# Feed-forward tiles multiplied as three rounded products instead of one plain fp32 product

**Profile.** One profiled execution on the slowest core, in us unless ns is written; L12 is line 12 of the kernel. 1 busy time (PEld: TensorE's weight loads), 2 busy tenths in 40 slices (PEclk: granted clock), 3 DMA queues, 4 the chain that ended last, 5 costly groups with the idle time before them and its releaser, 6 DMA issues.

```text
span 996.7 us, 11358 instructions; the slowest of 8 cores (979.3 to 996.7 us)
## 1 busy us (share of the span) xinstructions
PE 834.0 (84%) x4256; PEld 720.1 (72%) x4256; DVE 610.4 (61%) x1003; ACT 309.8 (31%) x554; POOL 22.1 (2%) x45
## 2 busy tenths in 40 slices
PE   1992999989989979953879968768869989999994
PEld 0750578678667658853759857658859989999993
DVE  2565989898799799734859889777771321000002
ACT  4432442222323222233547854557200020000001
POOL 0000000000000000010000000000000000000000
PEclk9995899899899889976979988969889999999997
DMA  8357334347245254788426843502623766777772
GB/s 255 132 166 246 137 106 157 108 168 233 78 166 179 85 168 135 227 260 295 142 75 183 254 131 123 172 22 85 212 74 130 223 204 182 223 230 228 219 228 29
DMA packets 54530, 166.13 MB, mean 167 GB/s; under 512 B 5990, under 2 KB 16699, under 8 KB 53580
## 3 DMA queue, kind: packets, MB, share of 16 engines
q1 hardware_dynamic: 38716, 129.88, 42.4%
q0 software_dynamic: 5904, 26.09, 7.6%
q10 hardware_dynamic: 9856, 9.44, 2.7%
HBM read 146.85 MB, written 18.53 MB: 166 GB/s over the span
## 4 chain that ended last, share of the span: by engine, by line
PE 58%; DVE 21%; ACT 8%; DMA 7%; issue 4%; SPq 1%; DVEq 1%; ACTq 0%
PE ps L905 21%; PE ps L1018 5%; PE ps L780 4%; PE ps L782 4%; PE ps L781 4%; PE ps L878 4%; DMA raw<-in_weights 3%; PE ps L963 3%; DVE temps L1467 2%; DVE temps L1468 2%; PE ps L820 2%; PE ps L839 2%; DVE raw L1393 2%; DMA decay<-in_decay 2%; PE ps L803 2%
## 5 line engine op out<-in xcount | busy, mean ns | idle before, releaser
L905 PE MATMUL ps<-h,raw 128*128 128x171 f32 x704 | 107.6, 311 | 2.8 <-DVE h L1578 2.8
L905 PE MATMUL ps<-h_own,raw 128*128 128x171 f32 (+1 forms) x576 | 91.6, 321 | 21.7 <-DMA raw<-in_weights 18.0
L780 PE MATMUL ps<-h_hi,w_hi 128*128 128x512 f32 x256 | 105.8, 413 | 3.2 <-DVE w_lo L1410 2.2
L905 PEld LDWEIGHTS ps<-h,raw 128*128 128x128 f32 x704 | 105.1, 192 | 3.0 <-issue 3.0
L905 PEld LDWEIGHTS ps<-h_own,raw 128*128 128x128 f32 x576 | 89.1, 198 | 23.6 <-DMA raw<-in_weights 19.6
L781 PE MATMUL ps<-h_lo,w_hi 128*128 128x512 f32 x256 | 102.9, 402 | 0.0
L782 PE MATMUL ps<-h_hi,w_lo 128*128 128x512 f32 x256 | 102.7, 401 | 0.0
L1593 DVE TENSOR_TENSOR acts<-acts,ps 128x171 f32<-128x171 f32 x22 | 7.3, 333 | 138.5 <-PE ps L905 138.5
L1137 ACT ACTIVATE kst<-ps 128x512 f32<-128x512 f32 (+1 forms) x40 | 22.2, 554 | 157.1 <-PE ps L878 152.6
L780 PEld LDWEIGHTS ps<-h_hi,w_hi 128*128 128x128 f32 x256 | 50.4, 197 | 17.2 <-issue 6.9
L940 PE MATMUL ps<-ab,fwd 128*128 128x256 f32 x256 | 58.3, 385 | 5.2 <-DVEq L1469 4.3
(11 more groups left out here) (220 smaller groups left out, 1355.8 us busy)
## 6 DMA issues: line engine op xcount, KB each, us to landing
raw<-in_weights SPq DMA_DIRECT2D x194, 512.0 KB, 4.7
k_in<-scratch_k_s SPq DMA_DIRECT2D x36, 256.0 KB, 5.3
scratch_u_s<-u_out POOLq DMA_DIRECT2D x16, 512.0 KB, 3.5
scratch_k_s<-kst ACTq DMA_DIRECT2D x32, 256.0 KB, 3.2
r_mats<-in_r_mats POOLq DMA_DIRECT2D x8, 896.0 KB, 6.4
x_tok<-in_x SPq DMA_DIRECT2D x8, 512.0 KB, 14.2
x_new<-scratch_u_s POOLq DMA_DIRECT2D x8, 512.0 KB, 5.5
xr<-scratch_u_s POOLq DMA_DIRECT2D x8, 512.0 KB, 5.3
```

Of the source, the lines that this page charges most:

```text
L780: mm(out, w_pair[0], x_pair[0], start=first, stop=False)
L905: ins = mm(ring.place(u)[:, 0:width], w_at(k), x_at(k), start=k == 0, stop=k == count - 1)
```

**Timings so far.**

- median of 3 runs: 1004.83 us (999.53 to 1089.22)
- profiled execution, its own time: 998.74 us
- its span (slowest core): 996.7 us
- spans of the 8 cores: 979.3 to 996.7 us
- granted TensorE clock, cores: 0.912 to 0.925
- PE, matmuls: busy 834.0 us (84%), 4256 instructions
- PEld, weight loads: busy 720.1 us (72%), 4256 instructions
- DVE (VectorE): 610.4 us (61%)
- ACT (ScalarE): 309.8 us (31%)
- DMA: 166.13 MB, mean 167 GB/s

**Computes.**

```python
    h = rmsnorm(x, n2) * (1 + sc2) + sh2
    gt, up = jnp.split(h @ w_gu, 2, axis=-1)
    x = x + g2 * ((jax.nn.silu(gt) * up) @ w_down)
...
    y_prompt = rmsnorm(xp, final_g)
    y_sample = rmsnorm(xs, final_g)
```

**Modification.** Three products (high weight by high activation, high weight by low activation, low weight by high activation) take the place of one plain product for all 66 feed-forward tiles. ScalarE writes a tile's high part and VectorE the low part into rings of four buffers each; the stream's buffer is given back once the low part is made. The normalised activations and the gated products are split in the same way, and widened by one column of zeros to 172 columns.

```diff
--- before.py
+++ after.py
@@ -61,6 +61,8 @@
 U_OUT = 2
 KST = 3
 K_IN = 4
+WIDTH = OWN + 1
+W_RING = 4
 
 
 def real_dft_even(o, z, temp, out):
@@ -376,6 +378,7 @@
 
 
 PH1, PH2, FFN = first_half(), second_half(), ffn_order()
+FFN_AT = {unit: n for n, unit in enumerate(FFN)}
 OWN_PROJ = [x for x in PH2 if x[0] in ("x2", "ry", "g")]
 
 
@@ -541,6 +544,11 @@
         x1 = sb(tail, "x1", [P, KD, OWN])
         h2, sq2, rstd2 = sb(tail, "h2", [P, KD, OWN]), sb(tail, "sq2", [P, KD, OWN]), sb(tail, "rstd2", [P, 2, OWN])
         acts = [sb(tail, f"acts{s}", [P, OWN]) for s in range(3)]
+        h2_parts = sb(tail, "h2_parts", [P, KD, 2, WIDTH], F32R)
+        act_parts = [sb(tail, f"act_parts{s}", [P, 2, WIDTH], F32R) for s in range(3)]
+        f_hi = [sb(tail, f"f_hi{s}", [P, D], F32R) for s in range(W_RING)]
+        f_lo = [sb(tail, f"f_lo{s}", [P, D], F32R) for s in range(W_RING)]
+        zeros = sb(tail, "zeros", [P, 2 * KD])
         y = sb(tail, "y", [P, KD, OWN])
         tail.close()
         st.close()
@@ -600,6 +608,9 @@
             sem("merged_made"), sem("x1_made"), sem("sq2_made"), sem("root2_made"), sem("rstd2_made"), sem("h2_made"))
         silu_made, act_made, down_done = sem("silu_made"), sem("act_made"), sem("down_done")
         y_made = sem("y_made")
+        fhi_made, flo_made = sem("fhi_made"), sem("flo_made")
+        h2_scaled, h2_high, act_high, act_f32 = sem("h2_scaled"), sem("h2_high"), sem("act_high"), sem("act_f32")
+        parts_padded = sem("parts_padded")
 
         mm = nc.tensor.matmul
         fn = nc.scalar.activation
@@ -624,9 +635,10 @@
         for j in range(KD):
             tile_done[TILE["c", j]] = B.done_at(("yc", j))
             tile_done[TILE["o", j]] = A.done_at(("o", j))
-        for unit in OWN_PROJ + FFN:
-            tile_done[TILE[unit]] = (down_done, unit[1] + 1) if unit[0] == "dn" else \
-                (B if unit[0] == "x2" else A).done_at(unit)
+        for unit in OWN_PROJ:
+            tile_done[TILE[unit]] = (B if unit[0] == "x2" else A).done_at(unit)
+        for unit in FFN:
+            tile_done[TILE[unit]] = (flo_made, FFN_AT[unit] + 1)
 
         K_UNITS = [("K", q, n) for kind, q, *_ in PH1 if kind == "K" for n in range(len(K_BANKS[q % 2]))]
         K_AT = {u: i for i, u in enumerate(K_UNITS)}
@@ -641,6 +653,14 @@
 
             n = 2 * at_pair[f]
             return temps[:, n:n + 2, :], temps[:, n + 4:n + 6, :]
+
+        def ffn_used(eng, n):
+
+            kind, j = FFN[n]
+            if kind == "dn":
+                eng.wait_ge(down_done, j + 1)
+            else:
+                A.filled(eng, FFN[n])
 
         block = ctx.enter_context(nc.Block())
         stream = dr["weights"]
@@ -1007,21 +1027,28 @@
 
             norm_sums(("n2", 0), 0)
             B.all_taken(pe)
-            for unit in FFN:
+            def part_product(out, n, k, x, first, last):
+                w_high, w_low = (part[n % W_RING][:, k * P:(k + 1) * P] for part in (f_hi, f_lo))
+                mm(out, w_high, x[:, 0, :], start=first, stop=False, skip_group_check=True)
+                mm(out, w_high, x[:, 1, :], start=False, stop=False, skip_group_check=True)
+                return mm(out, w_low, x[:, 0, :], start=False, stop=last, skip_group_check=True)
+
+            for n, unit in enumerate(FFN):
                 kind, j = unit
-                t = TILE[unit]
-                raw_loaded(pe, t)
+                pe.wait_ge(flo_made, n + 1)
                 if kind == "dn":
                     pe.wait_ge(act_made, j + 1)
                     for m in range(KD):
-
-                        ins = mm(ps[4 + m // 2][:, m % 2 * 256:m % 2 * 256 + OWN],
-                                 raw[t % RAW][:, m * P:(m + 1) * P], acts[j % 3][:], start=j == 0 and m % 2 == 0,
-                                 stop=j == FF - 1 and m % 2 == 1, skip_group_check=True)
+                        ins = part_product(ps[4 + m // 2][:, m % 2 * 256:m % 2 * 256 + WIDTH], n, m, act_parts[j % 3],
+                                           j == 0 and m % 2 == 0, j == FF - 1 and m % 2 == 1)
                     ins.then_inc(down_done, 1)
                 else:
-                    own_product(A, unit, OWN, lambda k: h2[:, k, :], lambda k: raw[t % RAW][:, k * P:(k + 1) * P], KD,
-                                h2_made if unit == FFN[0] else None)
+                    A.open(pe, unit)
+                    for k in range(KD):
+                        if n == 0:
+                            pe.wait_ge(h2_made, k + 1)
+                        ins = part_product(A.place(unit)[:, 0:WIDTH], n, k, h2_parts[:, k], k == 0, k == KD - 1)
+                    ins.then_inc(A.done_sem(unit), 1)
             norm_sums(("n3", 0), KD)
 
         @block.scalar
@@ -1223,15 +1250,36 @@
                 fn(rstd2[:, n, :], A.place(u)[:, 0:OWN], ACT.Sqrt, bias=eps[:, 0:1],
                    scale=1.0 / D).then_inc(A.free_sem(u), 1)
 
+            def high_part(n):
+                raw_loaded(act, TILE[FFN[n]])
+                if n >= W_RING:
+                    ffn_used(act, n - W_RING)
+                fn(f_hi[n % W_RING][:], raw[TILE[FFN[n]] % RAW][:], ACT.Copy).then_inc(fhi_made, 1)
+
             norm_root(("n2", 0), 0, 0)
-            for unit in FFN:
+            act.wait_ge(parts_padded, 4)
+            for k in range(KD):
+                act.wait_ge(h2_scaled, k + 1)
+                fn(h2_parts[:, k, 0, 0:OWN], h2[:, k, :], ACT.Identity,
+                   bias=mod[:, 3 * KD + k:3 * KD + k + 1]).then_inc(h2_high, 1)
+            for n in range(W_RING - 1):
+                high_part(n)
+            for n, unit in enumerate(FFN):
                 kind, j = unit
+                if n + W_RING - 1 < len(FFN):
+                    high_part(n + W_RING - 1)
                 if kind == "fg":
                     A.filled(act, unit)
                     if j >= 3:
 
+                        act.wait_ge(act_made, j - 2)
+                    fn(acts[j % 3][:], A.place(unit)[:, 0:OWN], ACT.Silu).then_inc(A.free_sem(unit), 1)
+                if kind == "fu":
+                    act.wait_ge(act_f32, j + 1)
+                    if j >= 3:
+
                         act.wait_ge(down_done, j - 2)
-                    fn(acts[j % 3][:], A.place(unit)[:, 0:OWN], ACT.Silu).then_inc(A.free_sem(unit), 1)
+                    fn(act_parts[j % 3][:, 0, 0:OWN], acts[j % 3][:], ACT.Copy).then_inc(act_high, 1)
             norm_root(("n3", 0), KD, 1)
 
         @block.vector
@@ -1574,25 +1622,47 @@
                         ALU.add))
                 dve.sem_inc(A.free_sem(u), 1)
                 dve.sem_inc(x1_made, 1)
-            def shift_h2(k):
-                ts(h2[:, k, :], h2[:, k, :], mod[:, 3 * KD + k:3 * KD + k + 1], None, ALU.add).then_inc(h2_made, 1)
-
+            def low_h2(k):
+                dve.wait_ge(h2_high, k + 1)
+                stt(h2_parts[:, k, 1, 0:OWN], h2[:, k, :], mod[:, 3 * KD + k:3 * KD + k + 1],
+                    h2_parts[:, k, 0, 0:OWN].bitcast(F32), ALU.add, ALU.subtract).then_inc(h2_made, 1)
+
+            def low_weight(n):
+                dve.wait_ge(fhi_made, n + 1)
+                if n >= W_RING:
+                    ffn_used(dve, n - W_RING)
+                tt(f_lo[n % W_RING][:], raw[TILE[FFN[n]] % RAW][:], f_hi[n % W_RING][:].bitcast(F32),
+                   ALU.subtract).then_inc(flo_made, 1)
+
+            own(nc.vector.memset(zeros[:], 0.0))
+            pad = h2_parts[:, :, :, OWN:WIDTH]
+            ts(pad.rearrange("p k a o -> p (k a o)"), zeros[:], 0.0, None, ALU.add).then_inc(parts_padded, 1)
+            for s in range(3):
+                ts(act_parts[s][:, :, OWN:WIDTH].rearrange("p a o -> p (a o)"), zeros[:, 0:2], 0.0, None,
+                   ALU.add).then_inc(parts_padded, 1)
             A.taken(dve, ("n2", 0))
             own(nc.vector.reciprocal(rstd2[:, 0, :], rstd2[:, 0, :]))
             for k in range(KD):
-                own.loose(stt(h2[:, k, :], x1[:, k, :], norm_a[:, KD + k:KD + k + 1], rstd2[:, 0, :], ALU.mult, ALU.mult))
+                stt(h2[:, k, :], x1[:, k, :], norm_a[:, KD + k:KD + k + 1], rstd2[:, 0, :], ALU.mult,
+                    ALU.mult).then_inc(h2_scaled, 1)
                 if k:
-                    shift_h2(k - 1)
-            own.settle()
-            shift_h2(KD - 1)
-            for unit in FFN:
+                    low_h2(k - 1)
+            low_h2(KD - 1)
+            for n in range(W_RING - 1):
+                low_weight(n)
+            for n, unit in enumerate(FFN):
                 kind, j = unit
+                if n + W_RING - 1 < len(FFN):
+                    low_weight(n + W_RING - 1)
                 if kind == "fu":
                     A.taken(dve, ("fg", j))
                     A.filled(dve, unit)
                     own(tt(acts[j % 3][:], acts[j % 3][:], A.place(unit)[:, 0:OWN], ALU.mult))
                     dve.sem_inc(A.free_sem(unit), 1)
-                    dve.sem_inc(act_made, 1)
```

(4 more changed lines are left out.)

**After the run.** New time over old: 1.189, so slower.

The changed kernel took 1188.66 us (median of 4 runs, 1184.74 to 1213.84) against 1002.18 us before (median of 4 runs): 1.189 times as long, with a 95% interval from 1.185 to 1.193. The profiled execution took 1184.74 us, its span on the slowest core is 1182.7 us (before 996.7), and the spans of the eight cores lie between 1173.2 and 1182.7 us. The experiments further down ran on chips where every core, in all six profiles, spent some 120 to 590 us at a granted clock of 0.81, which neither profile here shows, and where the kernel before took 1067.15 us (one run) and 1043.47 us (median of 8); so they are compared by the stage that was changed.

The account below looks back on a forecast made before the run. The prediction took TensorE, at the full granted clock, to bound the kernel where the change acts. It summed 1004.8 - 5 (products) + 7 (start) + 4 (handovers) to about 1011 us, between 994 and 1100.

Parts of the forecast that it names:

- slower by over 2%: Whole kernel: the outcome of a time more than 2% above the kernel before, given a chance of 0.50.
- these two ways: Feed-forward products: narrow rounded ones at four cycles a column, 1315 us, chance a quarter; at two, near 1090 us.
- The sum: Whole kernel: 1004.8 - 5 + 7 + 4, about 1011 us.
- 93 ns for a narrow product: Feed-forward products: floor per rounded product, from four one-column products in 0.37 us; 2.23 us a tile.
- the forecast gain of 5 us: Feed-forward part: 66 tiles at 24 x 93 ns take 147 us instead of 152.5 us.
- the 152.5 us before: Feed-forward part of the kernel before: 66 tiles of 2.31 us, 16 plain products of 144 ns each.
- The start: Before the first feed-forward product: eight activation halves and the first tile's two halves delay it by near 7 us.
- The further 4 us for handovers: Between the three engines: 4 us added to the kernel's time for handovers.
- The named way to the other side: Feed-forward products: narrow rounded ones run at four cycles a column, 6.9 us a tile, kernel 1315 us; chance a quarter.

**Why the prediction was wrong.**

It forecast 1011 us, within 994 and 1100 us; the kernel took 1188.66 us, against 1002.18 us before. The half that it gave to slower by over 2% rested on rounded products that take two or four cycles a column, which the runs refute (below): that this direction had a chance at all was luck. One of these two ways was priced at 1315 us with a chance of a quarter, which its own range left out.

**The main cause: the stage ran at half the TensorE clock.** The changed kernel has TensorE wait 9.5 us for the first split tile (2.8 us before). The granted clock falls from 1.00 to 0.50 in that wait (2.4 to 1.2 GHz), and the stream of 172-column rounded products, one every 211 ns, never lifts it again: the feed-forward stage takes 338.2 us instead of 155.5. With the wait filled by 33 plain products the clock stayed at 1.00 for the whole stage, the spacing was 111 ns and the stage took 177.1 us. So of the 183 us that the stage grew, 161 us are the clock; the other 22 us remain at the full clock, where 1584 products at 111 ns take longer than 1056 at 144 ns. The later first product adds 7 us, the last normalisation and the output were 4 us shorter in the profile, and 183 + 7 - 4 = 186 us is the difference of the two spans.

**Which step failed.** The sum took every price at the full clock and had no term for a stage that runs at half of it; this step, put at nothing without a reason, is worth 161 us. The trace before had the warning: its clock was at 0.50 when the stage's first products came at 822 us, and back at 1.00 from 826 us on. A change that lengthens the wait and thins the stream had to ask whether that recovery would still happen.

**What holds the level.** With the wait left in (9.3 us in that run) and 33 plain products put behind it, the clock came back in 4 us, and the rounded products then kept it to the end (stage 177.2 us). So the wait alone does no lasting harm. With the products padded by zeros to 256 columns, the clock came back by itself after 3 to 6 us, and the stage took 191.7 us. With 86 columns, half of the tokens left out, it fell 5 us into the stage although the wait had been filled. The 172-column stream stayed at whichever level it began, on all eight cores of each of these runs. The Trainium skill ("TensorE: Matmul & The Clock Gate", Part 1, "What's actually happening") says that the throttled state is the default and that activity releases it. The traces agree in that 33 plain products lifted the clock from 0.50 to 1.00; under the 172-column products it stayed at 0.50 for 338 us, with PE counted as busy for 40.00 of 40.00 us.

**The spacing: the size of a term was wrong.** The prediction took 93 ns for a narrow product, from four one-column products that took 0.37 us up to the next one. Measured at the full clock: 111 ns, both with 172 and with 86 columns. The trace before shows what the price from that burst left out:

```profile
155.42 0.63 PEld L864 LDWEIGHTS ps<-ident,nrm 128*128 128x128 f32 x4
...
155.97 0.19 PEld L780 LDWEIGHTS ps<-h_hi,w_hi 128*128 128x128 f32 x1
```

The first of the four loads began 0.21 us ahead of its product (155.63 us), beside the product before it, and from load to load the same four take 0.55 us, 138 ns each. As 172 and 86 columns cost the same, the weight load is what most likely sets the spacing, but no run changed the load. At 111 ns the 1584 products take 176 us and not 147, so the forecast gain of 5 us was a loss of some 23 us against the 152.5 us before. The Trainium skill ("TensorE: Matmul & The Clock Gate", "LDWEIGHTS (loading the stationary operand)") gives columns / 1.2 in ns, an estimate of 107 ns for 128 columns; at the full clock the 111 ns come near it. At half clock these runs show 211 ns, so here the spacing slowed down with the clock.

**The start: right, but for one term.** Near 7 us were forecast for the later first product. It came 6.9 us later (829.1 against 822.2 us, slowest cores), and the wait ahead of it grew by 6.7 us on every core. The work on VectorE and ScalarE stayed off the path, with 1225 and 1048 ns for a tile that TensorE multiplied in 5.1 us; at the full clock, with the wait filled, TensorE was still busy for 40.00 of 40.00 us beside 21.67 us on VectorE and 18.07 us on ScalarE. The further 4 us for handovers have no counterpart.

**The named way to the other side: wrong in its mechanism.** Rounded products narrower than 512 columns were feared to run at two or four cycles a column. They don't: 86 and 172 columns took the same time, 172 columns took 111 ns at 2.4 GHz, and 256 columns took 213 ns at 1.2 GHz, one cycle a column. Nor is the rounded type what keeps the clock down: rounded products held 1.00 for a whole stage once they began at it, and the kernel before, with its plain products cut to 86 columns and no rounded product in the stage, ran at the same 0.50 and 211 ns, and its stage grew from 155.5 to 226.1 us with half the multiplications gone.

**Without the clock, what is left of the change.** At the full clock the stage is still 22 us longer, and by the same sum as above, 22 + 7 - 4, the kernel would be some 25 us slower, an estimate. With the wait filled, core 0 needed 1019.3 us, against 994.1 us before, also 25 us more; but 136 us of its earlier stages ran at a clock of 0.81, so that this agreement is in part chance.

**What to carry to other kernels.**

Before replacing a few long matmuls by many short ones, price a short one from a long run of such products and not from a burst: each brings its own weight load, and from 172 to 86 columns nothing was saved here. Then ask of every stage which clock it starts at and whether its own stream lifts that clock: the 172-column products held the full clock and yet did not win it back after a wait. Where a change puts a preparation in front of such a stage, keep TensorE working through the wait, or put products that lifted the clock before, here plain ones of 171 columns, right behind it.

**What the runs showed that I had not expected.**

- Less work made a stage slower: plain products with 86 of 171 columns took 226.1 us instead of 155.5, as the clock went to 0.50.
- More work made it faster: 256 columns instead of 172 took 191.7 us instead of 338.2.
- A clock of 0.50 and one of 1.00 each stayed for a whole stage under the same instructions (338.2 and 177.1 us).
- The spacing that did not depend on the columns scaled nearly with the clock: 111 ns at 1.00, 211 ns at 0.50.
